# A hybrid decoder layer: Silu and output gate through tanh, convolution taps out of PSUM, value weights split ahead of the key copies

### Which function is being tuned?

```python
xc = conv1d_causal(x_m, conv_w, taps=4) + conv_b
xc = silu(xc)                                   # silu(y) = y * sigmoid(y)
q = einsum('bshe,hef->bshf', xc, w_mq) * E ** -0.5
k = einsum('bshe,hef->bshf', xc, w_mk)
ht = mlstm_chunkwise(q, k, v, i_pre, logf)      # gates: logf = log_sigmoid(g + b)
hn = (ht - mean) * rsqrt(var + eps) * mh_norm_g
out = sigmoid(o_m) * hn
```

### Which lines change?

The Silu and the output gate use sigmoid(y) = (1 + tanh(y / 2)) / 2. ACT computes the tanh, DVE does one operation, (t + 1) * y, and the factor 1/2 goes into the copies of `mqT` and `mkT` and, for the gate, into a product of `om` with `mhg` that is formed before the gate arrives. The convolution's first tap is the ACT instruction that used to copy `x_m`: it reads the bank, multiplies by the last tap's weight and adds the bias. The other three taps read the bank directly on DVE, each on a shifted range; `xm` and its zeroed border are gone, and PE now waits for the finished convolution, not for the copy, before it writes the bank again. On ACT the taps stand ahead of the KA quarters, and all four VM quarters ahead of the key copies. On DVE the gate rows come ahead of the first score block.

```diff
-            pe.wait_ge(xm_copied, 2)
+            pe.wait_ge(conv_done, 2)
             wide(pb, KA, (0, 1), k_done)
...
             for j in range(2, PAIRS):
-                pe.wait_ge(xm_copied, j + 1)
+                pe.wait_ge(conv_done, j + 1)
...
+            act.wait_ge(small_in, 16 * small_dmas)
+            for h in range(MH):
+                act.wait_ge(xm_done, h + 1)
+                run(cy[:, h, :], pb[h][:], ACT.Identity, scale=conv_sb[:, h, TAPS - 1:TAPS],
+                    bias=conv_sb[:, h, TAPS:TAPS + 1]).then_inc(tap_done, 1)
+
+            def silu_tanh(h):
+                act.wait_ge(conv_done, h + 1)
+                run(xc[:, h, :], cy[:, h, :], ACT.Tanh, scale=0.5).then_inc(conv_tanh, 1)
+
             high_part(KA, 0)
             high_part(KA, 1)
-            act.wait_ge(zeroed, 2)
-            for h in range(MH):
-                act.wait_ge(xm_done, h + 1)
-                run(xm[:, h, TAPS - 1:TAPS - 1 + S], pb[h][:], ACT.Copy).then_inc(xm_copied, 1)
...
+            for i in range(SUBS):
+                high_part(VM, i)
...
-            high_part(VM, 0)
-            high_part(VM, 1)
             copy_keys(2)
-            high_part(VM, 2)
-            high_part(VM, 3)
             copy_keys(3)
...
-            run(og[:], og[:], ACT.Exp, scale=-1.0).then_inc(o_exp, 1)
+            run(og[:], og[:], ACT.Tanh, scale=0.5).then_inc(o_tanh, 1)
...
-                dve.wait_ge(xm_copied, h + 1)
-                y = cy[:, h, :]
-                dep(v.tensor_scalar(y, xm[:, h, 0:S], conv_sb[:, h, 0:1], conv_sb[:, h, TAPS:TAPS + 1],
-                                    ALU.mult, ALU.add))
-                for j in range(1, TAPS):
-                    ins = v.scalar_tensor_tensor(y, xm[:, h, j:j + S], conv_sb[:, h, j:j + 1], y, ALU.mult, ALU.add)
-                    if j < TAPS - 1:
+                dve.wait_ge(tap_done, h + 1)
+                for back in range(1, TAPS):
+                    y = cy[:, h, back:S]
+                    ins = v.scalar_tensor_tensor(y, pb[h][:, 0:S - back], conv_sb[:, h, TAPS - 1 - back:TAPS - back], y,
+                                                 ALU.mult, ALU.add)
+                    if back < TAPS - 1:
...
-                dve.wait_ge(conv_exp, h + 1)
-                dep(v.tensor_scalar(xc[:, h, :], xc[:, h, :], 1.0, None, ALU.add))
-                dep(v.reciprocal(xc[:, h, :], xc[:, h, :]))
-                v.tensor_tensor(xc[:, h, :], xc[:, h, :], cy[:, h, :], ALU.mult).then_inc(xc_ready, 1)
+                dve.wait_ge(conv_tanh, h + 1)
+                v.scalar_tensor_tensor(xc[:, h, :], xc[:, h, :], 1.0, cy[:, h, :], ALU.add,
+                                       ALU.mult).then_inc(xc_ready, 1)
...
+            dep(ins)
+            dep(v.scalar_tensor_tensor(om[:], om[:], 0.5, mhg[:], ALU.mult, ALU.mult))
 
             dve.wait_ge(o_low_copied, 1)
             v.tensor_tensor(og[:], qb[1][0:T, :], og[:], ALU.add).then_inc(o_ready, 1)
-            dve.wait_ge(o_exp, 1)
-            dep(v.tensor_scalar(og[:], og[:], 1.0, None, ALU.add))
-            dep(v.reciprocal(og[:], og[:]))
-            dep(v.tensor_tensor(og[:], og[:], mhg[:], ALU.mult))
-            v.tensor_tensor(om[:], om[:], og[:], ALU.mult).then_inc(om_ready, 1)
+            dve.wait_ge(o_tanh, 1)
+            v.scalar_tensor_tensor(om[:], og[:], 1.0, om[:], ALU.add, ALU.mult).then_inc(om_ready, 1)
```

More of the change, by code:

```diff
@@ L182, in build @@
                                        ("wq_d", [P, KD, W], F32))
-        xm = sb(ctx, "xm", [P, MH, S + TAPS])
         cy = sb(ctx, "cy", [P, MH, S])
+        sb(ctx, "beside_cy", [P, MH, S])
         wo_a, wo_a_lo, ln2_sb = overlaid(("wo_a", [P, HALF_K, D], F32), ("wo_a_lo", [P, HALF_K, D], F32R),
@@ L244, in build @@
         xm_half = sem("xm_half")
-        xm_done, xm_copied, conv_done, conv_exp, xc_ready = (sem(n) for n in (
-            "xm_done", "xm_copied", "conv_done", "conv_exp", "xc_ready"))
+        xm_done, tap_done, conv_done, conv_tanh, xc_ready = (sem(n) for n in (
+            "xm_done", "tap_done", "conv_done", "conv_tanh", "xc_ready"))
         gates_done, gates_copied, gate_pre, gate_ln, rows_ready = (sem(n) for n in (
@@ L256, in build @@
             "turned_rows", "decay_args", "decay_ready", "st_done", "ptm_ready", "num_done"))
-        mvar_ready, msd_ready, o_done, o_low_copied, o_ready, o_exp, om_ready = (sem(n) for n in (
-            "mvar_ready", "msd_ready", "o_done", "o_low_copied", "o_ready", "o_exp", "om_ready"))
+        mvar_ready, msd_ready, o_done, o_low_copied, o_ready, o_tanh, om_ready = (sem(n) for n in (
+            "mvar_ready", "msd_ready", "o_done", "o_low_copied", "o_ready", "o_tanh", "om_ready"))
         catm_done, catm_hi_ready, catm_lo_ready = (sem(n) for n in ("catm_done", "catm_hi_ready", "catm_lo_ready"))
@@ L417, in _ @@
             pe.wait_ge(wg_lo_ready, 1)
-            pe.wait_ge(zeroed, 4)
+            pe.wait_ge(zeroed, 3)
             stacked(qb[0][0:LROW + GCOLS, :], wg_hl, lambda k: (x_hi[:, k, :], x_lo[:, k, :]), gates_done)
@@ L688, in _ @@
                 high_part(QA, i)
+            act.wait_ge(small_in, 16 * small_dmas)
[6 more added lines that the diff above has]
+                run(xc[:, h, :], cy[:, h, :], ACT.Tanh, scale=0.5).then_inc(conv_tanh, 1)
             high_part(KA, 0)
             high_part(KA, 1)
-            act.wait_ge(zeroed, 2)
-            for h in range(MH):
-                act.wait_ge(xm_done, h + 1)
-                run(xm[:, h, TAPS - 1:TAPS - 1 + S], pb[h][:], ACT.Copy).then_inc(xm_copied, 1)
-            def silu_exp(h):
-                act.wait_ge(conv_done, h + 1)
-                run(xc[:, h, :], cy[:, h, :], ACT.Exp, scale=-1.0).then_inc(conv_exp, 1)
-            act.wait_ge(small_in, 16 * small_dmas)
             act.wait_ge(gates_done, 1)
@@ L707, in _ @@
             high_part(KA, 3)
-            silu_exp(0)
-            silu_exp(1)
+            silu_tanh(0)
+            silu_tanh(1)
             act.wait_ge(q_done, 1)
             run(qrow[:], qb[1][:], ACT.Copy).then_inc(q_copied, 1)
-            silu_exp(2)
-            silu_exp(3)
+            silu_tanh(2)
+            silu_tanh(3)
             act.wait_ge(gate_pre, 1)
@@ L762, in _ @@
             act.wait_ge(mq_done, 1)
-            run(mqT[:], small(qb[3], 0), ACT.Copy, scale=float(ME) ** -0.5).then_inc(mq_copied, 1)
+            run(mqT[:], small(qb[3], 0), ACT.Copy, scale=0.5 * float(ME) ** -0.5).then_inc(mq_copied, 1)
             high_part(VA, 0)
@@ L768, in _ @@
             act.wait_ge(mk_done, 1)
-            run(mkT[:], small(qb[3], 1), ACT.Copy).then_inc(mk_copied, 1)
+            run(mkT[:], small(qb[3], 1), ACT.Copy, scale=0.5).then_inc(mk_copied, 1)
             copy_turned(0)
@@ L948, in count_weights @@
                 v.tensor_scalar(sw[p % 2][:], sw[p % 2][:], rden[:, p:p + 1], None, ALU.mult).then_inc(p_ready, 1)
-            mask_scores(0)
             dve.wait_ge(gate_ln, 1)
@@ L963, in _ @@
             v.tensor_scalar(neg_fm[:], neg_fm[:], -1.0, None, ALU.mult).then_inc(rows_ready, 1)
+            mask_scores(0)
             count_weights(0)
```

1 line of the change is left out of this document (removed).

### What did one profiled run look like?

How to read it: one execution, slowest core, us unless ns; L and a number is a source line. 1 busy time by engine, 2 the same in 40 slices (tenths; PEclk the granted TensorE clock), 3 DMA queues, 4 the chain that set the end, 5 groups by cost and what they waited for, 6 DMA issues and landing times.

```text
span 395.4 us, 3400 instructions; the slowest of 8 cores (388.5 to 395.4 us)
## 1 busy us (share of the span) xinstructions
PE 314.6 (80%) x1107; PEld 177.4 (45%) x1107; DVE 254.4 (64%) x560; ACT 111.4 (28%) x216; POOL 132.1 (33%) x98
## 2 busy tenths in 40 slices
PE   4999898578899969889869597669979758766563
PEld 3887676456688858575412143113343212111110
DVE  1562999997714285629997923996418984545555
ACT  3454629033334552622510005000321003000001
POOL 1001804542227360814305232433325425433100
PEclk9899999969999987969969889998998989999997
DMA  7997701450079306994999999999999999999981
GB/s 143 343 309 253 228 2 51 162 211 3 0 242 266 130 0 198 321 336 135 302 328 335 333 345 346 344 328 348 338 325 349 335 349 344 332 332 339 337 327 27
DMA packets 15121, 99.60 MB, mean 252 GB/s; under 512 B 1852, under 2 KB 2108, under 8 KB 4736
## 3 DMA queue, kind: packets, MB, share of 16 engines
q0 software_dynamic: 9360, 67.11, 49.9%
q1 hardware_dynamic: 5744, 32.27, 26.0%
HBM read 99.12 MB, written 0.26 MB: 251 GB/s over the span
## 4 chain that ended last, share of the span: by engine, by line
DVE 34%; PE 32%; DMA 22%; issue 7%; ACT 4%; POOL 0%; SPq 0%; DVEq 0%; POOLq 0%; ACTq 0%
DMA tile<-in_experts,eidx 17%; PE small L642 10%; PE proj L353 8%; DMA raw<-in_w_in 5%; DVE xd L1173 4%; DVE xc L928 3%; DVE cy L917 3%; PE proj L616 3%; PE proj L622 1%; DVE cy L914 1%; DVE adiag L1181 1%; DVE xc L929 1%; DVE h L1063 1%; PE small L407 1%; DVE xc L927 1%
## 5 line engine op out<-in xcount | busy, mean ns | idle before, releaser
L642 PE MATMUL small<-tile,adiag 128*64 128x512 f32 x256 | 126.1, 641 | 47.5 <-DVE adiag L1181 47.4
L1241 POOL DMA_INDIRECT tile<-in_experts,eidx x63 | 68.8, 1092 | 125.6 <-PE small L642 108.8
L1173 DVE CUSTOM_DVE_ANT_0 xd<-tile,h 128x1024 f32<-128x1024 f32 x64 | 78.3, 1224 | 34.6 <-DMA tile<-in_experts,eidx 33.0
L642 PEld LDWEIGHTS small<-tile,adiag 128*64 128x64 f32 x256 | 34.9, 146 | 136.8 <-DVE adiag L1181 76.6
L1218 POOL TENSOR_TENSOR lo<-raw,hi 128x1024 fp32r<-128x1024 f32 x16 | 39.9, 2522 | 61.0 <-ACT hi L681 61.0
L866 ACT ACTIVATE gel<-dots 128x1 f32<-128x1 f32 x64 | 12.8, 202 | 133.3 <-DVE dots L1173 133.2
L1181 DVE TENSOR_SCALAR adiag<-cst,gel,gate 128x64 f32<-128x64 f32 x64 | 22.4, 350 | 31.3 <-ACT gel L866 31.1
L353 PE MATMUL proj<-hi,x_hi 128*128 128x512 f32 x64 | 28.2, 441 | 3.9 <-POOL lo L1218 3.9
L353 PE MATMUL proj<-x_hi,hi 128*128 128x512 f32 x64 | 25.9, 405 | 5.0 <-DVE lo L897 3.7
L353 PE MATMUL proj<-hi,x_lo 128*128 128x512 f32 x64 | 26.2, 409 | 0.0
L353 PE MATMUL proj<-lo,x_hi 128*128 128x512 f32 x64 | 26.1, 408 | 0.0
(11 more groups left out here) (234 smaller groups left out, 446.4 us busy)
## 6 DMA issues: line engine op xcount, KB each, us to landing
raw<-in_w_in SPq DMA_DIRECT2D x10, 1024.0 KB, 8.7
wo_m<-in_w_out SPq DMA_DIRECT2D x1, 2048.0 KB, 8.8
wo_a<-in_w_out SPq DMA_DIRECT2D x1, 2048.0 KB, 13.4
wq_first<-in_w_query SPq DMA_DIRECT2D x2, 1024.0 KB, 8.6
wq_b<-in_w_query SPq DMA_DIRECT2D x1, 2048.0 KB, 16.6
wq_c<-in_w_query SPq DMA_DIRECT2D x1, 2048.0 KB, 21.9
wq_d<-in_w_query SPq DMA_DIRECT2D x1, 2048.0 KB, 25.6
x_raw<-in_xT SPq DMA_DIRECT2D x3, 512.0 KB, 12.2
```

Source lines behind the costliest of these rows:

```text
L642: ins = mm(acc_banks[i][0:T, :], adiag[n % DIAGS][:], tile[n % SLOTS][:, 1, i * 512:(i + 1) * 512], start=False, stop=n == TILES - 1)
L1173: v.tensor_tensor_reduce(out=xd[:], in0=tile[n % SLOTS][:, 0, :], in1=h1[:], scale=1.0, scalar=0.0, op0=ALU.mult, op1=ALU.add, accum_out=d ...
L1241: nc.gpsimd.indirect_dma_start(tile[n % SLOTS][:].rearrange("p a d -> p (a d)"), None, experts, bass.IndirectOffsetOnAxis(eidx[:, n // TOP ...
```

### How long did it take before?

| | |
|---|---|
| timed runs | 394.94, 399.15, 400.36 us; median 399.15 |
| profiled execution, slowest core | 395.4 us from its first to its last instruction; no other time is recorded for it |
| all cores | 388.5 to 395.4 us |
| busy: PE, DVE, ACT, POOL | 314.6, 254.4, 111.4, 132.1 us |
| chain that ended last, by engine | DVE 34%, PE 32%, DMA 22%, issue 7%, ACT 4% |

### Faster or slower?

New time over old: 0.944, so faster.

The changed kernel takes 375.69 us (median of four runs, 375.50 to 376.49); the kernel before took 398.60 us beside it (four runs, 394.94 to 400.36). The ratio is 0.944, its 95% interval 0.940 to 0.948: 22.9 us less, where 18.9 were forecast. Some executions, of whichever kernel, fall into a slower state: the ratios in this document leave them out, the medians do not. The profiled execution of the changed kernel took 375.63 us, with 373.8 us between the first and the last instruction of its slowest core (the eight cores have 367.8 to 373.8).

A forecast was written before the change was run, and what follows sets the result against it. The DMA-bound gathers at the end keep their length, so time saved in TensorE's front counts: 5.0 + 4.0 + 2.6 + 1.4 + 3.1 + 2.8 = 18.9 us off 399.15, about 380 us; range 373 to 388.

The forecast's parts named there:

- POOL waits in KA: TensorE from the first QA matmul to the first scores: 1.1 us of its five POOL waits goes.
- POOL waits in VM0: TensorE from the first scores to `xc` times `w_mq`: the other 3.9 us of the five POOL waits goes.
- first wait for `sw`: TensorE's wait for attention weights before the turned gate rows: 1.4 us, forecast to go.
- second wait for `sw`: TensorE's wait for attention weights after the turned gate rows: 1.4 us, forecast to stay.
- Part 1: The convolution: taps from PSUM cost 0.75 us each beside POOL; first at 34.8, all twelve done by 43.8.
- Part 2: Work queued on the scalar engine comes earlier, so TensorE's five POOL waits go: 5.0 us.
- Part 3: Silu: the `xc` wait (4.0 us), half clock behind it (2.6) and first `sw` wait (1.4) go.
- Part 4: Output gate: the `om` wait (3.1 us) and the half clock behind it (2.8) go.
- A: Value weights split too early, so keys and `qbd` come late: 3.9 us lost, 384 us; chance 0.09.
- B: TensorE's clock stays low behind `xc` and `om`: 2.6 + 2.8 us lost, 385.6 us; chance 0.09.
- C: PSUM taps and gate operations cost 2.76 us each, as in POOL collisions: slower, 403.4 us; chance 0.03.
- D: A and B together, plus late small loads holding back the KA splits by 4.8 us: 394.3 us; chance 0.05.

The follow-up runs named there:

- a3: The changed kernel with the taps reading an SBUF copy of `x_m` again, at the new place: 381.11 us, ratio 0.947 to the kernel before.
- d1: The changed kernel with both LayerNorms' intermediate kept in PSUM, so the second operation reads one SBUF operand: 372.90 us, ratio 0.935 to the kernel before.
- a4: The changed kernel with the four VM copies back among the key copies: 378.79 us, ratio 0.942 to the kernel before.
- f1: The kernel before with the split of the last two VA quarters moved behind the third masked block's exponent: 402.26 us, ratio 0.997.
- c1: The kernel before with idle matmuls put into TensorE's waits for the last `xc` (four) and for `om` (three): 397.52 us, ratio 0.998.
- a1: The changed kernel with the output gate back to Exp, add, reciprocal and two products: 385.06 us, ratio 0.956 to the kernel before.
- b1: The kernel before with only the output gate changed to tanh: 395.96 us, ratio 0.989.
- c2: The a1 kernel with three idle matmuls in TensorE's wait for `om`: 383.78 us, ratio 0.954 to the kernel before.
- d2: The d1 kernel with the convolution's weights on a semaphore of their own: 376.60 us, ratio 0.937 to the kernel before.
- b2: The kernel before with the convolution edit alone, first tap on ACT ahead of the KA copies, three from PSUM: 391.43 us, ratio 0.981.

### Why the prediction held, and where it missed

By its own terms, against the stages (change and before):

| term of the sum | forecast | measured |
|---|---|---|
| POOL waits in KA | 1.1 | 1.5 |
| POOL waits in VM0 | 3.9 | 5.0 |
| wait for `xc` and half clock behind it | 4.0 + 2.6 | 6.5 |
| first wait for `sw` | 1.4 | 2.7 (1.7 on the core that the profile shows) |
| second wait for `sw` | 0, stays | 1.3 |
| wait for `om` | 3.1 | 3.2 |
| half clock behind it | 2.8 | 1.7 (3.0 on that core) |
| indices and first gather | 0 | -0.7 |

**Part 1 held.** A tap from PSUM costs 0.75 beside POOL, as the earlier trace rows had it; the bound of 2.76 is what a3 comes near (6.36 for three, one tap operation 2.63). The late bound of 34.3 for the first tap was a safe one: ACT starts at 31.8 to 33.6 on seven cores and at 35.35 on the late one, released by the small loads on all but two. The end, given as 43.8, is 45.2 on the late core and earlier on all others. In the Trainium skill, SBUF — State Buffer, section "Who interferes with whom", a vector instruction with two SBUF inputs contends with a GpSimd instruction that reads SBUF, and one with a single SBUF input does not, outside the modes in which it uses the port pair that it shares with GpSimd (2-port modes). The rows of the change, of a3 and of d1 agree with it: 0.75 against 2.1 on average beside POOL. In d1 the operand's place is the one edit; in a3 four operations more come with it.

**Part 2 held, with slack.** Ln is through at 54.1 instead of 51.6 (the three gate operations did meet POOL), keys and `qbd` are there at 59.5 instead of 57.5, both partly this core's late start. VM0's term was too small: four waits of 3.9 us in sum cost 5.0, 0.27 us more each. The text had named this, as 1.5 us over eight waits, and left it out of the sum. Putting VM ahead of the keys, costed at nothing, is worth nothing (a4).

**Part 3 missed a step: "The second stays".** The reason given was that what the vector engine does from the turned gate rows on is unchanged. Its operations are, their neighbours are not. DVE and POOL, before and then the change, behind the copy of `rT` at 96.16 and 84.11:

```profile
97.88 1.67 DVE L975 TENSOR_TENSOR decay<-decay,cst 128x256 f32<-128x256 f32 x1
...
100.08 2.28 DVE L945 CUSTOM_DVE_ANT_0 sw<-sw,mask_sb 128x512 f32<-128x512 f32 x1
...
96.87 4.95 POOL L1218 TENSOR_TENSOR lo<-raw,hi 128x1024 fp32r<-128x1024 f32 x2 [7.31 <-ACT hi L681]
```

```profile
85.82 0.43 DVE L969 TENSOR_TENSOR decay<-decay,cst 128x256 f32<-128x256 f32 x1
...
86.77 2.29 DVE L941 CUSTOM_DVE_ANT_0 sw<-sw,mask_sb 128x512 f32<-128x512 f32 x1
...
83.55 4.97 POOL L1210 TENSOR_TENSOR lo<-raw,hi 128x1024 fp32r<-128x1024 f32 x2 [3.11 <-ACT hi L681]
```

POOL's two passes started 0.7 us behind `rT` and now start 0.6 ahead of it, because the scalar engine splits those quarters earlier. Then L969 meets the end of the first pass and one collision of two remains: 1.67 - 0.43 = 1.24 us, about the wait of 1.4. f1 shows the same from the other side. (On cores 2, 3 and 7 of before there was no second wait: TensorE ran part of sw2 at half clock there, 0.81 to 0.84 on average, and came too late to wait; sw2 took 16.5 to 17.1.)

The first wait for `sw` was costed at its printed length on the slowest core. There sw1 falls by 1.7. On cores 1 to 4 of before VM1 had less half clock (0.87 granted on average instead of 0.76; 13.0 to 13.2 us instead of 14.3 to 14.4), and the wait was longer by as much, 2.7 to 2.9 us instead of 1.4 to 1.6, since `sw` does not come sooner for it (c1). So the two stages together are the honest term: 4.0 + 2.6 + 1.4 = 8.0 forecast, 8.9 measured (18.3 to 18.4 us on seven cores of before, 9.4 in the change).

**Part 4 held for the wait and for the slowest core's clock.** a1 and b1 give the wait 3.2 and the clock 1.6 us, and c2 the clock's 1.6 by itself, all by the stages. The 2.8 was read from the core that the profile shows, where it is right. On two cores of before there was no half clock at that place at all.

**The sum.** The stages give 2.5 us more than forecast, and the span came out at 373.8 instead of 376.5, 2.7 less. The other 1.9 are in the last line: 3.75 us were carried over from the profiled span to the median of the timed runs. The profiled runs of this study that have a time of their own lie 1.8 to 2.2 above their span (375.63 and 373.8 here), so the profiled execution of before was probably a quick one among its runs, of about 397.2 us (an estimate, 395.4 + 1.8), and the sum should have been set against that. That both errors fall the same way is chance. The lower end of 373 was right for its reasons: the second `sw` wait and the cost of each wait beyond its printed length both came.

**Rivals.** A: the keys are early. B: the clock is at 1.00 in both windows. C: the taps did not lengthen; a3 is the nearest thing to it, and even two SBUF operands cost 1 to 2 us, since the convolution then still ends 3.6 us sooner than it did (53.1 against 56.8, medians of the cores). D: nothing of it.

### What carries over to other kernels?

Where VectorE works beside GpSimd, ask first what each operation reads from SBUF: with one operand in PSUM the twelve taps were 6.4 us shorter and the LayerNorm 2.3, with as many of these operations as before. How much of it reaches the time is another matter: 1 to 2 us of the 10.5 by which a3's convolution is longer, but 1.9 of the 2.3 on one chip (d2), where nothing lay behind to absorb it. An operation with one tensor from SBUF can be slowed too (L912 in a3). When several waits stand in a row, removing one or speeding up what lies between them pays only if the next producer moves too (c1: 3.8 us of TensorE time and none of the total; b2: 11.5 us in two stages, 3.5 given back in the next two). Cost a wait from start to start over all cores, not by its printed idle time on the slowest one.
